# Sample softmax: maximum kept during the evictions, exponentials in quarters

**Trace summary.** The page is one execution under the profiler, slowest core; times in us unless marked ns, Lnnn a source line. Parts: engine busy times, 40 slices in busy tenths (PEclk is TensorE's granted clock), DMA queues, the critical chain, the costliest instruction groups (busy, mean ns, idle before and its releaser), DMA issues.

```text
span 2429.0 us, 25525 instructions
## 1 busy us (share of the span) xinstructions
PE 1857.7 (76%) x8405; PEld 1030.9 (42%) x8406; DVE 919.7 (38%) x2215; ACT 665.0 (27%) x1008; POOL 208.4 (9%) x237
## 2 busy tenths in 40 slices
PE   3499995558765508977798699999933669999994
PEld 2355553444321104654465444444422334444443
DVE  2401226873658897742212500000047830000005
ACT  1301221004546605622201322222232222222212
POOL 0000000002210000024200000000030000000002
PEclk9699996678976658988899799999956779999996
DMA  5300001002267610056500498752150056688316
GB/s 222 131 0 2 5 6 30 8 11 52 67 211 275 246 35 1 1 176 246 174 0 2 162 326 315 289 199 95 52 186 4 2 213 215 224 301 295 147 52 223
DMA packets 150651, 315.66 MB, mean 130 GB/s; under 512 B 29709, under 2 KB 96777, under 8 KB 144409
## 3 DMA queue, kind: packets, MB, share of 16 engines
q1 hardware_dynamic: 114257, 186.04, 22.3%
q0 software_dynamic: 27088, 94.87, 11.3%
q10 hardware_dynamic: 9216, 33.56, 3.4%
HBM read 365.69 MB, written 48.58 MB: 171 GB/s over the span
## 4 chain that ended last, share of the span: by engine, by line
PE 46%; DVE 12%; DMA 4%; ACT 2%; issue 2%; POOL 1%; DVEq 0%; ACTq 0%; SPq 0%; POOLq 0%
PE ps L2020 18%; PE ps L2030 9%; PE ps L1752 5%; PE ps L2006 2%; DMA arena<-y_rows,slots 1%; PE ps L1633 1%; PE ps L1966 1%; PE ps L1691 1%; PE ps L1643 1%; PE ps L1665 1%; DVE arena L2448 1%; DMA arena<-in_cache_k_dram,rows_past 1%; DVE arena L2125 1%; DVE hT L564 1%; DVE arena L1420 1%
## 5 line engine op out<-in xcount | busy, mean ns | idle before, releaser
L2020 PE MATMUL ps<-arena,hT 128*128 x1024 | 455.4, 598 | 3.4 <-ACT hT L2077 3.4
L2020 PEld LDWEIGHTS ps<-arena,hT 128*128 128x128 f32 x1024 | 191.5, 192 | 221.9 <-issue 221.9
L2030 PE MATMUL ps<-arena,hT 128*128 x512 | 230.5, 593 | 2.3 <-ACT arena L2090 2.3
L2223 DVE TENSOR_TENSOR hT<-hT,ps 128x256 f32<-128x256 f32 x64 | 27.0, 421 | 466.9 <-ACT hT L2084 466.9
L437 PE MATMUL ps<-arena,hT 128*128 128x512 f32 (+5 forms) x576 | 172.9, 462 | 1.2 <-ACT arena L522 1.2
L2306 POOL DMA_INDIRECT hT<-h_rows,tok_of x64 | 60.2, 941 | 886.6 <-PE ps L2006 572.8
L2030 PEld LDWEIGHTS ps<-arena,hT 128*128 128x128 f32 x512 | 92.4, 190 | 95.5 <-issue 95.5
L2084 ACT ACTIVATE hT<-ps 128x256 f32<-128x256 f32 x64 | 24.6, 385 | 374.6 <-PE ps L2020 374.6
L437 PEld LDWEIGHTS ps<-arena,hT 128*128 128x128 f32 (+1 forms) x576 | 93.6, 183 | 75.4 <-issue 70.4
L1752 PE MATMUL ps<-hT,arena 128*128 128x352 f32 x384 | 116.4, 467 | 3.1 <-DMA arena<-in_w_out_dram 3.1
L2229 DVE COPY hT<-ps 128x256 f32<-128x256 f32 x64 | 27.2, 425 | 233.0 <-PE ps L2012 233.0
(11 more groups left out here) (455 smaller groups left out, 2598.6 us busy)
## 6 DMA issues: line engine op xcount, KB each, us to landing
arena<-in_w_gate_dram SPq DMA_DIRECT2D x64, 1024.0 KB
arena<-in_w_up_dram SPq DMA_DIRECT2D x64, 1024.0 KB
arena<-in_w_down_dram SPq DMA_DIRECT2D x64, 1024.0 KB
arena<-in_w_ada_dram SPq DMA_DIRECT2D x40, 1024.0 KB, 5.1
y_rows<-arena ACTq DMA_DIRECT2D x64, 512.0 KB, 3.7
arena<-in_w_ada_dram SPq DMA_DIRECT2D x4, 2048.0 KB, 23.3
h_rows<-arena SPq DMA_DIRECT2D x16, 512.0 KB, 3.4
arena<-in_w_in_dram SPq DMA_DIRECT2D x1, 5408.0 KB, 29.9
```

What stands on the lines that cost most here:

```text
L2020: last = pe.matmul(ps[:, 2 + k % 2, :], v.xt[:, k % 2, d], v.w[:, bass.ds(slot + d * 512, 512)], start=(d == 0), stop=(d == DT - 1))
L2030: last = pe.matmul(ps[:, 5 + c, :], v.hidt[:, k % 2, f], v.w[:, bass.ds(slot + (4096 + f * D + c * 512), 512)], start=(f == 0), stop=(f == 1))
```

**Timings so far.**

| what | before |
|---|---|
| time, median of 3 runs | 2430.07 us (2429.91 to 2435.28) |
| the profiled execution's own time | 2430.85 us |
| its span | 2429.0 us |
| PE busy | 1857.7 us (76%) |
| DVE busy | 919.7 us (38%) |
| ACT busy | 665.0 us (27%) |
| PE share of the chain that ended last | 46% |
| granted TensorE clock, mean of the run | 0.858 |
| granted clock 1103 to 1111 us, no PE work | 0.63 |
| granted clock 1111 to 1115 us | 0.50 |
| granted clock 1115 to 1124 us | 0.98 |

**Reference program.**

```python
def sparse_attend(q, k_sel, v_sel, valid):
    ...
    s = jnp.einsum('btkgd,btnkd->btkgn', qg, k_sel.astype(jnp.float32)) * hd ** -0.5
    s = jnp.where(valid[:, :, None, None, :], s, -jnp.inf)
    pr = jax.nn.softmax(s, axis=-1)
    o = jnp.einsum('btkgn,btnkd->btkgd', pr, v_sel.astype(jnp.float32))
```

**Change tried.** VectorE's evictions of the scores become tensor_scalar instructions that multiply by one and also write the maximum of their chunk; the maximum of the tile is then taken over these nine numbers. The exponentials are made in five instructions (four of 1024 columns and one of 4), each with a sum of its own and a semaphore step of its own. The transposes of a chunk wait for the exponential that covers it. VectorE adds the five sums. In the second half ScalarE waits until the first half's sums have been used.

```diff
+    v.part_mx, v.part_sum = m.small[:, 260:269], m.small[:, 320:325]
...
+def score_parts(v):
+
+    return [v.ps[:, 1024 * k:1024 * (k + 1)] for k in range(4)] + [v.ps[:, PAST:PAST + NT]]
...
     def turn_probs(half, c):
         if c >= 2:
             pe.wait_ge(s["act_pts"], NCH * half + c - 1)
+        pe.wait_ge(s["act_se"], 5 * half + c // 2 + 1)
...
-        pe.wait_ge(s["act_se"], half + 1)
         turn_probs(half, 0)
...
         act.wait_ge(s["dve_sm"], half + 1)
-        ch.mark(act.activation(v.ps, v.ps, ACT.Exp, bias=v.smx[:, 1:2], scale=SCALE, accum_out=v.srs[:, 0:1]), s["act_se"], half + 1)
+        if half:
+            act.wait_ge(s["dve_steps"], step("dve_osb", 0))
+        for k, part in enumerate(score_parts(v)):
+            ch.mark(act.activation(part, part, ACT.Exp, bias=v.smx[:, 1:2], scale=SCALE, accum_out=v.part_sum[:, k:k + 1]), s["act_se"], 5 * half + k + 1)
...
-            ch.mark(dve.tensor_copy(v.ps[:, 512 * c:512 * c + n], ps[:, (4 + c % 2) if c < NCH else 6, 0:n]), s["dve_ss"], k + 1)
-        ch(dve.tensor_reduce(v.smx[:, 0:1], v.ps, AX, ALU.max))
+            ch.mark(dve.tensor_scalar(v.ps[:, 512 * c:512 * c + n], ps[:, (4 + c % 2) if c < NCH else 6, 0:n], 1.0, None, ALU.mult, ALU.max,
+                                      accum_out=v.part_mx[:, c:c + 1]), s["dve_ss"], k + 1)
+        ch(dve.tensor_reduce(v.smx[:, 0:1], v.part_mx, AX, ALU.max))
         ch.mark(dve.tensor_scalar(v.smx[:, 1:2], v.smx[:, 0:1], -SCALE, None, ALU.mult), s["dve_sm"], half + 1)
-        dve.wait_ge(s["act_se"], half + 1)
+        dve.wait_ge(s["act_se"], 5 * (half + 1))
+        ch(dve.tensor_reduce(v.srs[:, 0:1], v.part_sum, AX, ALU.add))
```

**Effect.** Run time stayed within half a per cent, down by 0.24%.

The kernel with the change took 2426.1 us (median of 17 runs, 2420.05 to 2431.0), the kernel before 2431.84 us in the same comparison (17 runs, 2427.27 to 2436.23). The ratio is 0.9976, 95% interval 0.9968 to 0.9984: faster by 0.24%, that is 5.8 us (3.9 to 7.8). The profiled executions have spans of 2424.3 and 2429.0 us.

The account below looks back on a forecast made before the run. The prediction took the serial softmax, run once per half, to bound the change: 4.4 us gained per half (clock high) or about 2.9 (low), 5.8 to 8.8 us over both, likeliest 7.7, giving 2422.4 us, range 2419.5 to 2425.5.

Parts of the forecast that it names:

- The softmax is serial: Sample softmax, once per half: nothing overlaps, and the gather released by the second chunk of value products ends the half.
- The maximum: Softmax of each half: the 4.42 us maximum over 4100 columns becomes one over nine, about 0.15 us; net gain 4.0 us.
- The 0.25 us that the forecast charged: Last two score evictions, which also keep a maximum: 0.25 us added (estimate); earlier ones fit VectorE's idle time.
- The quarters bring nothing: ScalarE runs all five exponentials, about 5.5 us, before its first copy, which started after 5.06 us; costs about 0.5 us.
- The clock: TensorE idles some 2.4 and 3 us; if the clock stays high, first value products and next transposes give back 0.9 us.
- The forecast's other case, the clock low: First value products start low without transposes just ahead: another 0.6 us lost, leaving about 2.9 us gain per half.

**Why the prediction was right in its direction and wrong in its size.**

The measured gain is 5.8 us (3.9 to 7.8), and its main cause is that the maximum over 128x4100 (4.42 us per half, on the only path) became one over nine numbers (0.16 us). With that alone, and the exponential whole, the kernel was 7.8 us faster than before (4.9 to 10.7); with the quarters alone it was 2.7 us slower (0.5 to 4.9).

- **The softmax is serial, and the landing of the gather that the second value group releases ends each half.** The first part is right: from the first half's last full eviction to the output projection, which covers both halves, it took 100.27 us before and 94.24 us after. The second part stops too early. The last value products did wait for that gather, but the second half's key transposes then waited for a gather queued behind it (2.64 us before, 1.15 us after), and at the end of the second half the output projection waited for the load of its own weights (3.13 us before, 1.46 us after), which is issued once the sixth value group is done. Both are released by later value groups, so they move with the softmax too: of the 6.03 us, 3.23 were gained up to the second half's last full eviction and 2.80 behind it.
- **The maximum: 4.0 us net per half forecast.** Measured 4.25 us up to the exponentials' start (5.63 to 1.38 us behind the last full eviction). The 0.25 us that the forecast charged for evictions that also keep a maximum did not arise: the last full one takes 0.69 us, as the plain copy did, and the 0.08 us in which its accumulator is read mostly overlaps with it.
- **The quarters bring nothing, because ScalarE's first copy stands behind all five exponentials: 5.5 us to the copy forecast.** Right: from the exponentials' start to the first copy 5.52 us after, 5.06 before. With the copies of the first two chunks moved behind the second exponential, the copy came after 2.55 us, and the kernel was 12.9 us faster than before.
- **The clock: forecast to stay high over the two shorter waits, giving back 0.9 us per half.** This is the step that failed. In the kernel with the change the granted clock was 1.00 while TensorE was idle for 2.35 us behind the last score, 0.55 over the transposes that followed, and 0.50 through the next wait of 3.0 us and both value groups. From the first value product to the released gather it took 5.14 us instead of 3.84 before, so 1.3 us per half were lost where 0.9 was to be won. Up to the released gather the gain per half is then 4.25 - 0.42 (products later behind the exponentials) - 1.30 = 2.53 us. The forecast's other case, the clock low, was 2.9 us per half and 5.8 in sum; it was not the one held likelier. That its sum meets the measured gain is in part luck: it put the loss by the low clock at 0.6 us instead of 1.30, and in the profiled executions about 1.0 us that was gained behind the gathers, which it did not count, made up for most of that.
- **What shows that it was the clock.** With 14 and 22 spare transposes put into the two waits of the changed kernel the clock stayed at 1.00, the value groups took 1.08 us each instead of 1.93 and 1.94, and the gather was released 2.15 us sooner. But that kernel took 2425.08 us, hardly less than the change. In the first half 0.25 us of the 2.15 was left in the end: the gathered values took 0.65 us longer to come, the last value products ran at 0.50 behind 3.99 us of waiting (3.64 us, against 3.38), and so did the next half's key transposes (3.68 us, against 2.80). In the second half 1.65 us stayed. So the high clock at this place would not have brought all that the forecast counted for it; the forecast followed the time only as far as the released gather.
- **A small gain that was not foreseen.** In the change the last value products of the first half take longer (3.38 us at 0.60 on average, before 1.96 at 1.00), but off the path, as the key transposes behind them wait for their own gather. These start after 1.15 us of waiting instead of 2.64 and run at 0.67 on average instead of 0.50: the copy of the first transposed keys comes 2.89 us behind their start instead of 3.73. That is 0.8 us of the 6.0. No run tests whether the shorter wait is the reason.
- **The range, 2419.5 to 2425.5 us, missed 2426.1.** Two things came together. The kernel before was taken at 2430.07 us from three runs; over the 17 runs of the comparison its median was 2431.84. The measured 5.8 us off 2430.07 would have been 2424.3, and the forecast 7.7 us off 2431.84 would have been 2424.1; both lie in the range.

The Trainium skill, "TensorE: Matmul & The Clock Gate", section "HAM oscillation — how this bites in real kernels", describes how a wait for data between short pieces of matrix work lets the clock fall, so that each piece starts slow again. The trace of the kernel with the spare transposes agrees: 3.99 us of waiting ahead of the last 64 value products, and these at 0.50 and 3.64 us. Behind waits of about 3 us the traces show both levels: 1.96 us at 1.00 in the kernel before (3.10 us of waiting), 3.64 us at 0.50 with the maximum alone (2.98 us).

**What to carry to other kernels.**

A statistic that is taken in one pass over a finished tile can be kept during the evictions that fill it, where the evicting engine has idle time; here that took 4.25 us per half off a serial path. Splitting a producer so that its consumer may start early brings nothing while the next step of the chain stands behind the whole producer in the same engine's program: look through each engine's order to the end of the chain, and move that step too. Work for TensorE that comes in smaller pieces between waits is to be costed at the clock of each piece, and on to the next wait that takes the gain back.

**What the runs showed of the hardware.**

- An eviction of 128x512 from PSUM that also keeps a maximum took 0.69 us, as long as the plain copy, and 0.08 us for reading the accumulator, mostly overlapped; the nearest row of the kernel before, a pass over SBUF with an accumulator, was 742 ns.
- Waits of nearly the same length left the clock different. The last value products of the first half ran at 1.00 behind 3.10 us of waiting in the kernel before, at 0.60 on average behind 2.97 us in the kernel after, and at 0.50 behind 2.98 us in the kernel with the maximum alone. In all three TensorE had worked at the high level (1.00) for over 6 us when the wait began. So the length of the wait alone did not tell the clock behind it.
- Transposes held the clock. With 14, 8 and 22 transposes of 128x128 as TensorE's only work and 0.68 and 1.38 us of waiting between, the granted clock stayed at 1.00 up to the value products; without the 14 and 22, and with 2.35 and 3.04 us of waiting, it was 0.55 in the eight transposes and 0.50 behind them.
